# Hybrid encoder trunk: another order of the projection's tiles, dilated units turned one slot later, and values ahead of the scores

### Which function is being tuned?

```python
def hybrid_layer(x, g, w_in, rpb, w_dw, b_dw, ln_g, ln_b, w_pw, b_pw, w_out, pos):
    h = rms_norm(x, g)
    z = h @ w_in
    aq, ak, av, ag, bq, bk, bv, bg, ca, cb, cg = jnp.split(z, splits, axis=-1)
    ...
    ya = neighbourhood_attention(heads(aq, NA_HEADS), heads(ak, NA_HEADS), heads(av, NA_HEADS), rpb)
    ya = ya * jax.nn.silu(ag)
    yb = dilated_attention(rotary(heads(bq, DIL_HEADS), pos), rotary(heads(bk, DIL_HEADS), pos),
                           heads(bv, DIL_HEADS))
    yb = yb * jax.nn.silu(bg)
    yc = conformer_conv(ca, cb, w_dw, b_dw, ln_g, ln_b, w_pw, b_pw) * jax.nn.silu(cg)
    return x + jnp.concatenate([ya, yb, yc], axis=-1) @ w_out

def reference(x, ...):
    for l in range(DEPTH):
        h = hybrid_layer(h, ...)
    return rms_norm(h, final_g)
```

### What was edited?

IN_TILES: ca2 moves behind bk2, so that bv0, bq2 and bg0 come one tile earlier and bv1 two. LAG goes from 2 to 3: a dilated unit's turn, and the values of each pair, move one slot back, and the values now stand in front of the scores of that slot. The store and load of the values on SyncE follow the new places of bv0 and bv1. Five probability buffers of 384 columns lie in the room of the four of 512; the local units get places of their own among them and are still turned two slots behind. Three steps of the LayerNorm move one slot back, and the emptying of a cg tile waits for the low part of the branch's own activations.

```diff
--- before.py
+++ after.py
@@ -47,8 +47,8 @@
 
 
 IN_TILES = [("cb", 0), ("bq", 0), ("ca", 0), ("bk", 0), ("cb", 1), ("ca", 1), ("bq", 1), ("cb", 2), ("bk", 1),
-            ("ca", 2), ("bv", 0), ("bq", 2), ("bg", 0),
-            ("bk", 2), ("bv", 1), ("bg", 1), ("bv", 2),
+            ("bv", 0), ("bq", 2), ("bg", 0), ("bv", 1),
+            ("bk", 2), ("ca", 2), ("bg", 1), ("bv", 2),
             ("aq", 0), ("ak", 0), ("av", 0), ("bg", 2),
             ("aq", 1), ("ak", 1), ("av", 1), ("ag", 0),
             ("ag", 1), ("cg", 0), ("cg", 1), ("cg", 2)]
@@ -75,9 +75,10 @@
 DPAIRS = DIL_HEADS // 2
 UPP = 8
 UNITS = PAIRS * UPP
-LAG = 2
+LAG = 3
 PROBS = LAG + 2
-SLOTS = UNITS + LAG + 1
+TURN_LAG = 2
+SLOTS = UNITS + CT
 DUNITS = DPAIRS * UPP
 LOCAL, BATCH = UNITS - DUNITS, 4
 Y_OF_PAIR = [2, 3, 4, 0, 1]
@@ -122,7 +123,7 @@
 
 
 
-LN_SUM, LN_MEAN, LN_COL, LN_BC, LN_SILU = 24, 25, 28, 30, 31
+LN_SUM, LN_MEAN, LN_COL, LN_BC, LN_SILU = 24, 25, 29, 31, 32
 
 
 def taps_in(c=None, n=None):
@@ -177,7 +178,7 @@
         s_hi = sb("s_hi", [P, CT, SEQ], F32R)
         s_lo = sb("s_lo", [P, CT, SEQ], F32R)
         th = sb("th", [P, SEQ])
-        prob = sb("prob", [P, PROBS, SEQ])
+        prob = sb("prob", [P, 2 * BATCH * NKEY])
         pT = sb("pT", [P, 2, QT, SEQ])
 
         raw = pT[:, :, :, :].rearrange("p r a (b t) -> p (r a b) t", t=P).rearrange("p (r k) t -> p r k t", r=RAW)
@@ -400,8 +401,8 @@
 
             pairs = [(m, p) for m in range(l + 1) for p in range(PAIRS) if p % 2 == g % 2 and (m, p) <= (l, g)]
             return sum(16 * v_moves(p) for _, p in pairs)
-        V_STORES = {4: 0, 12: 1, 16: 2, 23: 3, 31: 4}
-        V_LOADS = {5: 0, 13: 1, 17: 2, 24: 3, 36: 4}
+        V_STORES = {2: 0, 8: 1, 16: 2, 23: 3, 31: 4}
+        V_LOADS = {3: 0, 9: 1, 17: 2, 25: 3, 36: 4}
         X_TILES = [(0, KD // 2), (KD // 2, KD)]
 
 
@@ -437,15 +438,23 @@
         def na_block(b, half):
             return ROWS * NA_LO[b] // NA_STEP + 2 * half
 
+        LAST_SLOT = DKEY * ((DUNITS - PROBS) % PROBS)
+        P_LOCAL = [LAST_SLOT, LAST_SLOT + NKEY, 0, NKEY]
+        P_TURNED = slice(2 * NKEY, 2 * NKEY + BATCH * NKEY)
+        assert P_LOCAL[1] + NKEY <= 2 * BATCH * NKEY and P_TURNED.stop <= LAST_SLOT
+
         def p_of(n):
 
             if n < DUNITS:
-                return prob[:, n % PROBS, 0:DKEY]
-            return prob[:, :, :].rearrange("p r t -> p (r t)")[:, NKEY * (n % BATCH):NKEY * (n % BATCH + 1)]
+                return prob[:, DKEY * (n % PROBS):DKEY * (n % PROBS + 1)]
+            at = P_LOCAL[n % BATCH]
+            return prob[:, at:at + NKEY]
 
         def p_turned(q):
 
-            return vs[:, 0:2 * SEQ] if q == 2 else (prob[:, 2:4, :], sq, None, zc)[q][:, :, :].rearrange("p r t -> p (r t)")
+            if q == 0:
+                return prob[:, P_TURNED]
+            return vs[:, 0:2 * SEQ] if q == 2 else (sq if q == 1 else zc)[:, :, :].rearrange("p r t -> p (r t)")
 
         def p_there(q):
 
@@ -759,7 +768,7 @@
                     pe.wait_ge(pt_ready, DUNITS * l + n)
                 for i in range(DKEY // P):
                     last = nc.tensor.transpose(tp[:, i * P:(i + 1) * P],
-                                               prob[:, n % PROBS, i * P:(i + 1) * P], ident[:, :])
+                                               p_of(n)[:, i * P:(i + 1) * P], ident[:, :])
                 last.then_inc(t_ready, 1)
 
             def v_of(g, i, block):
@@ -836,6 +845,8 @@
                     if n < UNITS:
                         in_tile(l, tile_at(n)[0], n % 2 * KD // 2, (n % 2 + 1) * KD // 2)
 
+                        if n >= UPP + LAG and n % UPP == LAG and n <= DUNITS + LAG:
+                            values(l, n // UPP - 1)
                         if n + 1 < UNITS and (n + 1) % 4 == 0:
                             scores(l, n + 1)
                     else:
@@ -844,8 +855,6 @@
                         open_tile(l, c)
                         pe.wait_ge(slo_ready, CT * (l + 1))
                         products(c, s_hi, s_lo)
-                    if n >= UPP + LAG and n % UPP == LAG and n <= DUNITS + LAG:
-                        values(l, n // UPP - 1)
                     if n == PV_LOCAL:
                         values(l, DPAIRS)
                     if LAG <= n < DUNITS + LAG:
@@ -1271,6 +1280,8 @@
                 elif kind == "ak":
                     scaled_by_column(keys[:, (DPAIRS + j) % 2, :], c, HD ** -0.5).then_inc(acc_free, 1)
                 else:
+                    if kind == "cg":
+                        dve.wait_ge(slo_ready, CT * l + j + 1)
                     scaled(y[:, Y_OF_GATE[kind] + j, :], c, 0.5).then_inc(acc_free, 1)
 
             def rotated(l, r):
@@ -1326,11 +1337,14 @@
 
                 g, h, b = unit(n)
                 dve.wait_ge(s_ready, UNITS * l + n + 1)
-                if PROBS <= n < DUNITS + PROBS:
+                if PROBS <= n < DUNITS:
 
                     dve.wait_ge(t_ready, DUNITS * l + n - PROBS + 1)
-                elif n >= PROBS:
-                    dve.wait_ge(p_blocks, LOCAL * l + n - PROBS - DUNITS + 1)
+                elif n < DUNITS + BATCH and n >= DUNITS:
+
+                    dve.wait_ge(t_ready, DUNITS * (l + 1) - PROBS + 1 + max(n - DUNITS - 1, 0))
+                elif n >= DUNITS:
+                    dve.wait_ge(p_blocks, LOCAL * l + n - BATCH - DUNITS + 1)
                 if g < DPAIRS:
                     w, add = DKEY, cnt[:, DKEY * b:DKEY * (b + 1)]
                 else:
@@ -1484,8 +1498,10 @@
                         maxima(l, n + 1)
                     if 0 < n <= UNITS:
                         reciprocal(l, n - 1)
+                    if n == DUNITS + LAG:
+                        turn_p(l, n - LAG)
                     if DUNITS + LAG <= n <= UNITS:
-                        turn_p(l, n - LAG)
+                        turn_p(l, n - TURN_LAG)
                     if n > UPP + LAG and n % UPP == LAG + 1 and n <= DUNITS + LAG + 1:
                         gated(l, n // UPP - 1)
                     if n == PV_LOCAL + 1:
```

### What did one profiled run look like?

One profiled execution on the slowest core, in us unless ns is written; L12 is line 12 of the kernel. 1 busy time (PEld: TensorE's weight loads), 2 busy tenths in 40 slices (PEclk: granted clock), 3 DMA queues, 4 the chain that ended last, 5 costly groups with the idle time before them and its releaser, 6 DMA issues.

```text
span 519.4 us, 10087 instructions
## 1 busy us (share of the span) xinstructions
PE 505.1 (97%) x3902; PEld 405.8 (78%) x3902; DVE 364.2 (70%) x741; ACT 243.8 (47%) x483; POOL 164.0 (32%) x224
## 2 busy tenths in 40 slices
PE   8999989999999999999999999999999999999995
PEld 7888867877777878778888887778778777778883
DVE  6879678879994666621558978868999756852424
ACT  6812155635556476522533223645455555752224
POOL 0114231322124556523521213332111445664101
PEclk9999999999999999999999999999999999999998
DMA  8724679968998898999513278996799889999973
GB/s 281 310 69 119 161 181 249 200 143 207 240 204 206 188 236 195 242 210 298 140 42 101 68 176 173 211 203 142 190 260 233 176 205 263 225 232 242 209 178 162
DMA packets 57423, 100.93 MB, mean 194 GB/s; under 512 B 20640, under 2 KB 34464, under 8 KB 57376
## 3 DMA queue, kind: packets, MB, share of 16 engines
q0 software_dynamic: 19648, 62.93, 53.9%
q1 hardware_dynamic: 37440, 37.17, 25.1%
q10 hardware_dynamic: 288, 0.19, 0.1%
HBM read 84.92 MB, written 5.90 MB: 175 GB/s over the span
## 4 chain that ended last, share of the span: by engine, by line
PE 66%; DVE 13%; DMA 11%; issue 3%; POOL 2%; SPq 2%; ACT 1%; POOLq 0%; DVEq 0%; ACTq 0%
PE acc L619 15%; PE acc L620 14%; PE acc L621 14%; DMA sq<-sq 6%; DVE ub L1318 3%; DVE y L1318 3%; DMA w_lo<-w_out 3%; PE sc L728 3%; SPq L503 2%; DMA w_hi<-w_in 2%; PE tp L761 2%; POOL sq L1118 1%; PE sc L681 1%; PE sc L682 1%; PE sc L683 1%
## 5 line engine op out<-in xcount | busy, mean ns | idle before, releaser
L619 PE MATMUL acc<-act_hi,w_hi 128*128 128x512 f32 x480 | 194.9, 406 | 0.5 <-DMA w_lo<-w_out 0.5
L620 PE MATMUL acc<-act_hi,w_lo 128*128 128x512 f32 x480 | 188.3, 392 | 0.0
L621 PE MATMUL acc<-act_lo,w_hi 128*128 128x512 f32 x480 | 187.8, 391 | 0.0
L619 PEld LDWEIGHTS acc<-act_hi,w_hi 128*128 128x128 f32 x480 | 90.5, 188 | 22.2 <-issue 3.9
L621 PEld LDWEIGHTS acc<-act_lo,w_hi 128*128 128x128 f32 x480 | 90.6, 189 | 20.0
L620 PEld LDWEIGHTS acc<-act_hi,w_lo 128*128 128x128 f32 x480 | 90.6, 189 | 17.2 <-issue 0.5
L887 ACT ACTIVATE w_lo<-w_hi 128x1024 fp32r<-128x1024 f32 (+1 forms) x62 | 62.0, 1000 | 69.6 <-DMA w_hi<-w_out 40.5
L1318 DVE SCALAR_TENSOR_TENSOR y<-ub,par,y 128x512 f32<-128x512 f32 x90 | 69.6, 773 | 0.0
L949 ACT ACTIVATE prob<-prob,nmx 128x384 f32<-128x384 f32 (+1 forms) x80 | 45.2, 565 | 49.0 <-DVE nmx L1340 49.0
L1090 POOL DMA_DIRECT2D w_lo<-w_in x40 | 36.1, 904 | 100.8 <-ACT w_lo L887 100.1
L1318 DVE SCALAR_TENSOR_TENSOR ub<-ub,par 128x512 f32<-128x512 f32 x84 | 63.8, 759 | 0.0
(11 more groups left out here) (149 smaller groups left out, 707.0 us busy)
## 6 DMA issues: line engine op xcount, KB each, us to landing
w_hi<-w_in POOLq DMA_DIRECT2D x40, 512.0 KB, 6.9
w_lo<-w_in POOLq DMA_DIRECT2D x40, 512.0 KB, 6.9
w_hi<-w_out POOLq DMA_DIRECT2D x16, 512.0 KB, 6.5
w_lo<-w_out POOLq DMA_DIRECT2D x16, 512.0 KB, 6.6
pT<-w_in SPq DMA_DIRECT2D x15, 512.0 KB, 3.6
v<-v_way SPq DMA_DIRECT2D x40, 112.0 KB, 5.1
sq<-sq SPq DMA_DIRECT2D x48, 64.0 KB, 4.1
v_way<-vs SPq DMA_DIRECT2D x24, 112.0 KB, 5.4
```

Of the source, the lines that this page charges most:

```text
L619: nc.tensor.matmul(to[:, :], w_hi[:, slot, k, :], a_hi[:, k, :], start=i == 0, stop=False)
L620: nc.tensor.matmul(to[:, :], w_lo[:, slot, k, :], a_hi[:, k, :], start=False, stop=False)
L621: last = nc.tensor.matmul(to[:, :], w_hi[:, slot, k, :], a_lo[:, k, :], start=False, stop=i == K - 1)
```

### How fast was the old version?

| what | value |
| --- | --- |
| time, median of 2 | 524.45 us (517.59 to 531.3) |
| the profiled execution's own time | 521.23 us |
| its span | 519.4 us |
| PE busy | 505.1 us (97%) |
| VectorE busy | 364.2 us (70%) |
| ScalarE busy | 243.8 us (47%) |
| GpSimd busy | 164.0 us (32%) |
| chain that ended last | PE 66%, DVE 13%, DMA 11%, issue 3% |
| granted TensorE clock, mean | 0.993 |

### What did the forecast say?

It took TensorE as the bound, 97% busy, with only small gaps to win. The tile order's 0.5 and 0.5 us a layer made about 2 us off 521.2, near 519.5; it predicted 520 us, 8 in 10 between 511 and 531.

### What happened to the run time?

The edit cost 1.8% of the run time.

| | before | after |
| --- | --- | --- |
| time, median | 522.36 us (10 runs) | 529.03 us (11 runs) |
| ratio to before | | 1.0183, 95% interval 1.0137 to 1.0228 |
| span of the profiled execution | 519.4 us | 527.3 us |
| PE busy | 505.1 us | 504.2 us |
| span less PE busy | 14.3 us | 23.1 us |

The kernel became slower by 1.8%. The ratio is taken from fast runs alone: three of the ten runs before were slow (529.77, 531.3 and 1260.62 us), so it is larger than the ratio of the two medians in the table. TensorE did the same 3,902 matmuls in nearly the same busy time; what grew is its idle time, by 8.8 us, and that covers the 7.9 us by which the profiled span grew.

The account below looks back on a forecast made before the run.

Parts of the forecast that it names:

- the one way to slower that was priced: First values' store and load meet the 10.59 us weight load; with later swaps, 3 us at two places a layer: about 533 us.
- That copy moves back by one slot together with the turn, so it stands behind the same ScalarE work as before.: ScalarE's copy out of tp: the turns' waits for it, 3.5 us in four, mostly stay; lag gains 0 to 1 us.
- The order of tiles: On VectorE and bq2's swap: the new tile order gains about 2 us together over both layers.
- VectorE's shorter stretch behind the rotary swaps: VectorE after bk2's swap: bv1 takes out about 1.9 us, ca2 puts two of about 0.7 back; some 0.5 us a layer.
- an earlier swap: bq2's swap starts earlier, which may give about 0.5 us more a layer.
- the gain of the lag: Turns and copies one slot later: the slack is mostly not real, so 0 to 1 us gained.
- The 10.5 us: VectorE after emptying bk2: said to wait 99.89 to 110.42 us for swap and rotation, 6.09 us of it DMA.

### Why was the prediction wrong?

The prediction was 520 us, a small gain of about 2 us; the median came to 529.03 us against 522.36, a ratio of 1.0183 (1.0137 to 1.0228). That 529.03 us lies between the 511 and 531 us that were stated is owed to the width of that range and not to its reasoning; the one way to slower that was priced is not the one that came.

**The main cause.** The dilated attention goes by pairs of heads, with eight units to a pair, one in each slot. TensorE turns (transposes) a unit's probabilities into the bank tp, ScalarE copies tp into pT, and after the eighth copy TensorE multiplies pT by the values of the pair. So a pair's values need the pair's last copy, and ScalarE runs its instructions in order. With a lag of two that copy stood at the start of an even slot, behind an odd slot's work: one exponential, whose maximum VectorE had already taken with its neighbour's, and one normalisation. With a lag of three it stands at the start of an odd slot, behind an even slot's work: an exponential that waits for a new pair of maxima (for the second pair it began 1.5 us after the turn was done, for the third before that), a normalisation, the negation of a whole weight tile (1.05 us), and in the slot of the third pair also three LayerNorm squares, with a wait of 1.44 us for GpSimd among them. TensorE's waits at the values for this copy grew from 0.3 to 6.8 us, and TensorE, with only 14.3 us of idle time in 519.4, had no room to make it up. Moving only this copy one slot earlier on ScalarE, with everything else of the change kept, brought the time from 529.03 to 522.03 us, a ratio of 0.9987 (0.9952 to 1.0022) to the kernel before.

**The step that failed: "That copy moves back by one slot together with the turn, so it stands behind the same ScalarE work as before."** It was said of the copies that free tp for the next turn, and from it the lag was given a gain of 0 to 1 us; the values as a second one to wait for a copy were left out. For a layer's 24 copies as a set the step is nearly right: half stand behind odd slots and half behind even ones whatever the lag, and TensorE's waits for turns went only from 3.5 to 4.8 us. But the values wait for one copy in eight, always of the same parity, and that one moved from the light slot to the heavy one. In place of a gain of 0 to 1 us there was a loss of about 7 us: with the lag and the values' place changed and the old order of tiles, the kernel took 529.26 us, a ratio of 1.0131 (1.0064 to 1.0198).

**The values in front of the scores.** The prediction gave this move no term at all. With the values behind the scores again, at the lag of three, the kernel took 524.73 us, a ratio of 1.006 (1.0014 to 1.0106): the scores need no copy and keep TensorE busy while ScalarE catches up. So of the loss some 4 us come from the place in front, and what is left, about 0.6%, is the cost of the longer lag. The place in front could not have cost this without the lag: scores stand in every fourth slot, and with a lag of two the slots of the dilated values hold none.

**The order of tiles.** The forecast was about 2 us of gain, from VectorE's shorter stretch behind the rotary swaps and an earlier swap (0.5 us each in each of two layers, which makes 519.2 us from 521.2 and not the 519.5 written; the gain of the lag is not in that sum). With only the new order of tiles and its stores and loads, and a lag of two, the kernel took 519.9 us, a ratio of 0.998 (0.9937 to 1.0023): about 1 us in the forecast's direction, and not distinct from nothing. The reading behind the forecast was off as well. The 10.5 us (99.89 to 110.42 us before) that VectorE was said to wait for swap and rotation are a piece of the chain of waits; VectorE worked in most of it and stood idle for 3.2 us, of which only the last 2.06 were for the rotation on GpSimd:

```profile
106.34 0.56 DVE L1340 CUSTOM_DVE_ANT_0 prob<-sc,cnt 128x384 f32<-128x384 f32 x1 [0.50 <-PE sc L728]
107.58 0.56 DVE L1340 CUSTOM_DVE_ANT_0 prob<-sc,cnt 128x384 f32<-128x384 f32 x1 [0.67 <-PE tp L761]
110.28 0.69 DVE L1282 TENSOR_TENSOR k<-zc,sq 128x512 f32<-128x512 f32 x1 [2.06 <-POOL sq L1118]
```

**The way to slower that was named was another one.** It was the values' store and load colliding with a weight load. That load took 10.59 us before and 10.79 us after, and the kernel with the new order, the same earlier stores and loads and a lag of two lost nothing (519.9 us). The slower case was sought in transfers, and not in what is queued in front of a copy.

**Reading it off the profile before.** ScalarE's rows before the change would have told it: the third pair's last copy started at 159.38 us, after 0.29 us of waiting for the turn, and behind it came an idle time of 2.63 us ended by VectorE's maxima, then 1.04 us of negation and the squares. What of that runs past the end of the turn, with GpSimd's part, is what a move by one slot puts in front of the copy, against the 3 us that lay between the end of the copy and the start of the values at 162.87 us.

The Trainium skill, in "Perfetto Trace Analysis", section "Optimization Strategy", tells the reader to find the gaps of the engine that limits, and what instruction will update the semaphore it waits on, and then to make that start sooner. The trace agrees: in the third pair the instruction was a copy of 0.47 us that could have begun at 164.94 us and began at 169.14, and starting the last copy of every pair sooner gave 7.0 us back. The same page, in "Identifying the Most-Contended Engine", calls the matmul busy share a poor measure of how close TensorE is to its roofline. No run here measures that distance; for comparing two kernels with the same matmuls the busy time did serve, since the span less it grew by 8.8 us with the loss.

### What carries over to other kernels?

Before shifting a stage by a slot in a software pipeline, list what each engine runs in that slot: a shift by an odd number of slots changes the company of anything that happens once in eight slots when the slots alternate between light and heavy. Ask of every consumer which instruction releases it, and not only of the one that waits most before the change. A short copy that a saturated engine waits for belongs in front of work that waits itself (here for the maxima, or for GpSimd's sum), even if its own engine then idles for it: here 3.43 us of idle ScalarE cost nothing, while 1.95 us of idle TensorE were lost. And where a consumer can be late, independent work put in front of it covers part of the wait: the scores here, with 4.3 us.

### What did the runs show of the hardware that was not expected?

In the kernel before, TensorE waited 2.02 us for a copy at 74 us, and then its granted clock fell: 0.57 over 75 to 79 us (at times its level of 1.2 GHz in place of 2.4), with matmuls of 0.63 us where 0.39 is usual, and 1.00 again from 79 us.

```profile
74.34 0.52 PE L761 MATMUL tp<-ident,prob 128*128 128x128 f32 x3 [2.02 <-ACT pT L962]
75.64 0.63 PE L620 MATMUL acc<-act_hi,w_lo 128*128 128x512 f32 x1
```

The window (columns as in the other windows):

```profile
75.00:79.00 4.00, 4.00 (x12) 3.02 (x11) 3.96 (x9) 2.42 (x6) 1.24 (x2) 0.57 0.83 171
```

After the change waits of 1.95 us (at 169.67 us) and 1.68 us (at 89.11 us) left it at 1.00; the matmuls behind the latter took their usual 0.39 us or so. The length of the wait alone does not tell the two cases apart. The clock also fell after 2.63 us (0.57 over 91 to 95 us, with the new order of tiles alone), after 1.96 us (0.63 over 426.3 to 430 us, with the old order and the lag of three) and after 1.88 us (0.60 over 79.7 to 84 us, with the values behind the scores), but it stayed at 1.00 over 89.5 to 93.5 us after a wait of 1.97 us (with the last copy in front). What else sets them apart was not tried.
